# Weight remainders, modulation rows and column products around a second feed-forward layer: who does them, and when

**Profiler page.** How to read it: one execution, slowest core, us unless ns; L and a number is a source line. 1 busy time by engine, 2 the same in 40 slices (tenths; PEclk the granted TensorE clock), 3 DMA queues, 4 the chain that set the end, 5 groups by cost and what they waited for, 6 DMA issues and landing times.

```text
span 1179.7 us, 22137 instructions
## 1 busy us (share of the span) xinstructions
PE 1054.5 (89%) x9609; PEld 893.6 (76%) x9622; DVE 484.7 (41%) x720; ACT 472.9 (40%) x638; POOL 461.6 (39%) x106
## 2 busy tenths in 40 slices
PE   7999999999999998999999999999999876556655
PEld 5899889899889987999788988998978643333333
DVE  2053331011027584432536878887342632121213
ACT  5454355545556753122254344356542421111112
POOL 4878747887870315103063344433753000000000
PEclk9999999999999999999999999998999897877788
DMA  9755564565553440002038888777427669999994
GB/s 356 240 179 179 178 197 144 186 203 178 181 175 110 145 159 2 4 4 64 12 126 334 306 319 326 276 267 267 159 92 275 246 247 421 421 421 422 422 422 182
DMA packets 99129, 260.93 MB, mean 221 GB/s; under 512 B 6368, under 2 KB 61024, under 8 KB 83184
## 3 DMA queue, kind: packets, MB, share of 16 engines
q1 hardware_dynamic: 93728, 249.78, 57.8%
q10 hardware_dynamic: 5328, 10.09, 2.5%
HBM read 258.80 MB, written 1.05 MB: 220 GB/s over the span
## 4 chain that ended last, share of the span: by engine, by line
PE 61%; issue 13%; DMA 13%; DVE 5%; POOL 4%; ACT 2%; SPq 1%; POOLq 0%; DVEq 0%; ACTq 0%
PE ps L1890 13%; PE ps L1891 13%; PE ps L1892 13%; DMA w_e<-in_w_expert_up 13%; POOL wlo L581 4%; PE ps L2645 4%; PE ps L1968 2%; PE ps L2252 2%; PE ps L2261 2%; PE ps L2265 1%; SPq L516 1%; ACT arena L644 1%; PE ps L2360 1%; PE ps L2067 1%; PE ps L2362 1%
## 5 line engine op out<-in xcount | busy, mean ns | idle before, releaser
L581 POOL TENSOR_TENSOR wlo<-raw,whi 128x2048 fp32r<-128x2048 f32 x93 | 438.8, 4730 | 408.9 <-ACT whi L634 392.3
L634 ACT ACTIVATE whi<-raw 128x2048 fp32r<-128x2048 f32 x116 | 220.2, 1910 | 59.0 <-DMA raw<-in_ffn_w 38.7
L1890 PE MATMUL ps<-Hh,whi 128*128 128x256 f32 x832 | 239.3, 288 | 4.8 <-POOL wlo L581 4.8
L1892 PE MATMUL ps<-Hh,wlo 128*128 128x256 f32 x832 | 237.0, 285 | 0.0
L1891 PE MATMUL ps<-Hl,whi 128*128 128x256 f32 x832 | 237.0, 285 | 0.0
L1890 PEld LDWEIGHTS ps<-Hh,whi 128*128 128x128 f32 x832 | 161.4, 194 | 8.7 <-POOL wlo L581 6.5
L1891 PEld LDWEIGHTS ps<-Hl,whi 128*128 128x128 f32 x832 | 161.4, 194 | 0.8 <-issue 0.2
L1892 PEld LDWEIGHTS ps<-Hh,wlo 128*128 128x128 f32 x832 | 161.2, 194 | 0.0
L2645 PE MATMUL ps<-w_e,arena 128*32 128x256 f32 x896 | 76.2, 476 | 71.9 <-DMA w_e<-in_w_expert_up 68.3
L2645 PEld LDWEIGHTS ps<-w_e,arena 128*32 128x32 f32 x896 | 37.2, 136 | 104.4 <-DMA w_e<-in_w_expert_up 71.7
L1890 PE MATMUL ps<-whi,Fh 128*128 128x512 f32 x256 | 99.8, 390 | 0.0
(11 more groups left out here) (392 smaller groups left out, 1777.7 us busy)
## 6 DMA issues: line engine op xcount, KB each, us to landing
raw<-in_ffn_w SPq DMA_DIRECT2D x64, 1024.0 KB, 5.6
w_e<-in_w_expert_up SPq DMA_DIRECT2D x32, 1024.0 KB, 17.9
w_e<-in_w_expert_down SPq DMA_DIRECT2D x32, 1024.0 KB, 18.6
arena<-in_w_ada SPq DMA_DIRECT2D x24, 1024.0 KB, 11.0
w_e<-in_w_expert_gate SPq DMA_DIRECT2D x24, 1024.0 KB, 23.1
raw<-in_sgu_w_in SPq DMA_DIRECT2D x16, 1024.0 KB, 6.4
raw<-in_rwkv_w_rkv SPq DMA_DIRECT2D x12, 1024.0 KB, 5.1
raw<-in_sgu_w_out SPq DMA_DIRECT2D x8, 1024.0 KB, 5.0
```

The lines of the kernel that those rows point to most:

```text
L581: pool.tensor_tensor(wlo[n % RING][:, :], raw[n % RING][:, :], whi[n % RING][:, :].bitcast(F32), ALU.subtract).then_inc(lo_done, 1)
L634: act.activation(whi[n % RING][:, :], raw[n % RING][:, :], ACT.Copy).then_inc(hi_done, 1)
L1890: pe.matmul(o, sh, mh, start=start, stop=False, skip_group_check=True)
L1892: return pe.matmul(o, sl, mh, start=False, stop=stop, skip_group_check=True)
```

**Old kernel.**

| | value |
|---|---|
| profiled execution, us | 1181.48 |
| its span, us | 1179.7 |
| TensorE busy, share of the span | 89% |
| VectorE busy | 484.7 us (41%) |
| GpSimd busy | 461.6 us (39%) |
| chain that ended last: PE; issue; DMA; DVE; POOL | 61%; 13%; 13%; 5%; 4% |
| granted clock, 735 to 740 us | 0.50 |
| granted clock, 810 to 820 us | 0.50 |
| granted clock, 745 to 800 us, each 5 us | 1.00 |

**Task.**

```python
# block one (two layers), then block two (one layer); 256 tokens, width 1024
x = x + squared_relu_mlp(rmsnorm(x, norm_ffn_g[1]), ffn_w1[1], ffn_w2[1])   # second feed-forward
x = rmsnorm(x, final_norm_g)                                                # end of block one
mod = silu(c) @ w_ada + b_ada            # six sections of 1024
sh_m, sc_m, gt_m, sh_f, sc_f, gt_f = split(mod, 6)
h = rmsnorm(x, norm_mix_g_2) * (1 + sc_m) + sh_m                            # opening of the third mixer
proj = h @ w_in
```

**Modification.** VectorE takes over the remainders of the last two pieces of the mixer's output, of all 32 pieces of the feed-forward, and of the first piece of the next projection. The `w_ada` units are now pairs of sections of one k row, in the order (0,1), (3,4), (2,5), and the loads are issued one by one in the order in which VectorE uses them. The column products are made in groups of four behind each piece of rounds 3 and 6. In the opening, additions to `x`, scaling and squares are interleaved by halves of the tokens, the two gate products stand ahead of the transposes, and the second root of block one's norm comes last.

```diff
+        ADA = ((0, 1), (3, 4), (2, 5))
+
+        def modulation_rows(section):
+
+            at = [s_ for pair in ADA for s_ in pair].index(section)
+            return macc[:, D * at:D * (at + 1)]
...
-        BY_VECTOR = (MIX_OUT - MIX) // 2
+        BY_VECTOR = sorted([*range(MIX + 1, MIX_OUT, 2), *range(MIX_OUT + 2, IN2 + 1)])
...
+            def ffn1_load(r, j):
+
+                sp.wait_ge(*(low_of_round(r - 1, j) if r else low_of(FFN1 + j - RING)))
+                src = (ffn_w1[1][:, :, 512 * r + 256 * j:512 * r + 256 * (j + 1)] if j < 2 else
+                       ffn_w2[1][:, 4 * r + 2 * (j - 2):4 * r + 2 * (j - 1), :])
+                sp.dma_start(piece(raw, FFN1 + j, KT if j < 2 else 2), src).then_inc(raw_in[j], 16)
+
+            def ada_load(r, j):
+
+                sections, k = ADA[(3 * r + j) // KT], (3 * r + j) % KT
+                src = krows(a["w_ada_2"][0])[:, k, :].rearrange("p (s d) -> p s d", s=NMOD)
+                sp.wait_ge(sem("ada_used"), 3 * r + j + 1)
+                sp.dma_start(tiles(slot(8 + j), 2), src[:, sections[0]:sections[1] + 1:sections[1] - sections[0], :]
+                             ).then_inc(sem(f"ada_in{j}"), 16)
...
-            ffn1_loads(0)
-            ada_loads(0, 0)
-            with sp.Fori(0, 3) as i:
-                ffn1_loads(None, i, 1)
-                ada_loads(0, i, 1)
-            with sp.Fori(0, 4) as i:
-                ffn1_loads(None, i, 4)
-                ada_loads(1, i)
+            for j in range(4):
+                ffn1_load(0, j)
+            for j in range(3):
+                ffn1_load(1, j)
+            for j in range(3):
+                ada_load(0, j)
+            for r in range(1, ROUNDS):
+                ffn1_load(r, 3)
+                ada_load(r, 0)
+                for j in range(3):
+                    if r + 1 < ROUNDS:
+                        ffn1_load(r + 1, j)
+                    if j < 2:
+                        ada_load(r, j + 1)
...
-            with pool.Fori(FIRST["rwkv_o"] // RING, FFN1 // RING) as i:
-                for n in range(RING):
-                    lo(n, i)
-            with pool.Fori(FFN1 // RING, IN2 // RING) as i:
-                for n in (0, 2):
-                    lo(n, i)
-            lo(IN2)
+            for n in range(MIX_OUT, MIX_OUT + 2):
+                lo(n)
...
                 for t in range(TT):
                     act.wait_ge(x_part, 4 * 3 + 2 * t + 2)
-                    act.activation(tiles(slot(4), 2)[:, t, :], Xv[:, t, :], ACT.Square, scale=D ** -0.5,
+                    act.activation(tiles(slot(4), 2)[:, 0, :], Xv[:, t, :], ACT.Square, scale=D ** -0.5,
                                    accum_out=ss_first[:, t:t + 1]).then_inc(sem("norm_ss"), 1)
-                    act.wait_ge(sem("norm_ss"), TT * nth("f") + t - 1)
-                    act.activation(std_first[:, t:t + 1], ss_first[:, t:t + 1], ACT.Sqrt, bias=eps
+                    act.wait_ge(sem("scaled_x"), t + 1)
+                    act.activation(tiles(slot(4), 2)[:, 1, :], scaled_x[:, t, :], ACT.Square, scale=D ** -0.5,
+                                   accum_out=ss[:, t:t + 1]).then_inc(sem("norm_ss"), 1)
+                    act.wait_ge(sem("norm_ss"), first_sum(t) + 1)
+                    act.wait_ge(sem("eps_first"), t + 1)
+                    act.activation(std[:, t:t + 1], ss[:, t:t + 1], ACT.Sqrt, bias=eps_first[:, t:t + 1]
                                    ).then_inc(sem("norm_std"), 1)
                 for t in range(TT):
-                    act.wait_ge(sem("scaled_x"), t + 1)
-                    act.activation(tiles(slot(4), 2)[:, t, :], scaled_x[:, t, :], ACT.Square, scale=D ** -0.5,
-                                   accum_out=ss[:, t:t + 1]).then_inc(sem("norm_ss"), 1)
-                    act.wait_ge(sem("norm_ss"), TT * nth(4) + t - 1)
-                    act.wait_ge(sem("eps_first"), t + 1)
-                    act.activation(std[:, t:t + 1], ss[:, t:t + 1], ACT.Sqrt, bias=eps_first[:, t:t + 1]
+                    act.activation(std_first[:, t:t + 1], ss_first[:, t:t + 1], ACT.Sqrt, bias=eps
                                    ).then_inc(sem("norm_std"), 1)
                 act.wait_ge(sem("modcol"), 2)
...
+                def low(n):
+
+                    dve.wait_ge(hi_done, n + 1)
+                    dve.tensor_tensor(wlo[n % RING][:, :], raw[n % RING][:, :], whi[n % RING][:, :].bitcast(F32), ALU.subtract
                                       ).then_inc(lo_vector, 1)
 
-                def ada(half, i, j):
-
-                    at = 1 if j == 2 else 2 * half
+                def ada(r, j):
+
+                    unit = 3 * r + j
+                    at, k = unit // KT, unit % KT
                     section, buf = macc[:, SLOT * at:SLOT * (at + 1)], slot(8 + j)
-                    dve.wait_ge(sem(f"ada_in{j}"), i * 16 + 16)
-                    if isinstance(i, int):
-                        k = i if j == 2 else 2 * (i - 4 * half) + j
-                        factor, opens = cact[:, k:k + 1], k == 0
+                    dve.wait_ge(sem(f"ada_in{j}"), 16 * r + 16)
+                    if k == 0:
+                        ins = dve.tensor_scalar(section, buf, cact[:, k:k + 1], None, ALU.mult)
                     else:
-                        factor, opens = cact[:, bass.ds(i if j == 2 else i * 2 + (j - 8 * half), 1)], False
-                    if not opens:
-                        dve.wait_ge(sem("ada_used"), i * 3 + (j + 3))
-                    if opens:
-                        ins = dve.tensor_scalar(section, buf, factor, None, ALU.mult)
-                    else:
-                        ins = dve.scalar_tensor_tensor(section, buf, factor, section, ALU.mult, ALU.add)
+                        dve.wait_ge(sem("ada_used"), unit + 3)
+                        ins = dve.scalar_tensor_tensor(section, buf, cact[:, k:k + 1], section, ALU.mult, ALU.add)
                     ins.then_inc(sem("ada_used"), 1)
 
-                def step(i, half=0, last=False):
-                    squared(i, 0)
-                    if layer == 1:
-                        low(i, 3)
-                        ada(half, i, 0)
-                    squared(i, 1)
-                    if layer == 1:
-                        ada(half, i, 1)
-                        if not last:
-                            low(i, 1, 1)
-                        ada(half, i, 2)
+                def round_of_ffn1(r):
+
+                    following = FFN1 + 4 * (r + 1)
+                    squared(r, 0)
+                    low(FFN1 + 4 * r + 3)
+                    ada(r, 0)
+                    squared(r, 1)
+                    low(following)
+                    ada(r, 1)
+                    if following < IN2:
+                        low(following + 1)
+                    ada(r, 2)
+                    if following < IN2:
+                        low(following + 2)
                 if layer == 1:
-                    low(0, 1)
-                    step(0)
-                    with dve.Fori(1, 4) as i:
-                        step(i)
-                    step(4, 1)
-                    step(5, 1)
+                    low(FFN1 + 2)
+                    for r in range(6):
+                        round_of_ffn1(r)
                     modulation(0)
                     dve.tensor_copy(wf_both[:, :], zeros_bf[:, 0:1].to_broadcast([P, 2 * KT * FR])).then_inc(sem("wf_low"), 1)
-                    step(6, 1)
+                    round_of_ffn1(6)
+                    modulation(1)
                     dve.wait_ge(sem("wf_low"), 1)
                     for odd in range(2):
                         dve.wait_ge(sem("c_sigmoid"), 2 + odd)
                         dve.tensor_tensor(wf_part(1, odd), w_f, wf_part(0, odd).bitcast(F32), ALU.subtract
                                           ).then_inc(sem("wf_low"), 1)
-                    step(7, 1, True)
+                    round_of_ffn1(7)
                 else:
-                    step(0)
+                    squared(0, 0)
+                    squared(0, 1)
                     with dve.Fori(1, FFN // 512) as i:
-                        step(i)
-                add_to_x(f"ffn{layer}", FIRST["rwkv_k"] if layer == 0 else FIRST["in2"])
+                        squared(i, 0)
+                        squared(i, 1)
+                    add_to_x("ffn0", range(4), FIRST["rwkv_k"])
 
             def flat(t):
                 return t.rearrange("p k t -> p (k t)")
@@ -1508,13 +1496,15 @@
                     if q + 1 < 4:
                         gated(q + 1)
                     low(q)
-                add_to_x("rwkv_o", FIRST["ffn1"])
+                for n in (MIX_OUT + 2, MIX_OUT + 3, FFN1, FFN1 + 1):
+                    weight_low(n)
+                add_to_x("rwkv_o", range(4), FIRST["ffn1"])
...
-                do(dve.tensor_tensor(modcol[:, at:at + 2 * KT], ps[:, 7, at:at + 2 * KT],
+                do(dve.tensor_tensor(modcol[:, at:at + 2 * KT], ps[:, 7 - m, at:at + 2 * KT],
...
```

(91 more changed lines are left out.)

**Estimate beforehand.** The prediction took TensorE to bound the feed-forward's rounds, though not at its full pace. It summed 9 us in the rounds and 1.5 in the opening to some 10.5 us gained, giving 1170.5 us, range 1163 to 1178.

**After the run.** Run time went down by 0.89%.

The changed kernel takes 1171.38 us (median of seven runs, 1168.94 to 1176.04) against 1182.67 us for the kernel before (seven runs, 1178.42 to 1183.64): the medians lie 11.3 us apart, and the ratio is 0.9911 (95% interval 0.9893 to 0.9928), which is 10.5 us. The profiled span went from 1179.7 to 1171.0 us.

The account below looks back on a forecast made before the run.

Parts of the forecast that it names:

- About 9 us in the rounds are waiting for GpSimd and slow clock, and come back since GpSimd leaves: Rounds 0 to 7: of 14.3 us lost, about 9 are waits for GpSimd's remainders and half clock; nearly all return.
- VectorE can carry it, 19.0 of 22.4 us a round: Rounds: four remainders, three modulation units and four hidden-half operations take VectorE 19.0 us against 22.4, with GpSimd idle.
- Each block of 16 column products costs about 5.5 us, between 7.54 us at half clock and half of that: Rounds 3 and 6: the first block's 5.5 us stay; the second block, from the opening, costs about 5.5 in round 6.
- The opening becomes VectorE's and ScalarE's chain, about 5.5 us, and 5.5 us are gained, with 1 to 2 more by the clock: Opening: a 5.5 us chain with gate products inside it gains 3 plus 2.5 us; quicker transposes may add 1 to 2.
- The opening gains 1.5 us after the products' price is paid: Opening: 3 plus 2.5 us gained against 5.5 paid in round 6, perhaps 1 to 2 by clock; 1.5 us counted.
- The strongest way to end slower: Column products in eight places: clock falls for 5 us behind each, eight times 2.5, 20 us, time about 1190 us.

**Why the prediction was right or wrong.**

The time was forecast at 1170.5 us (1163 to 1178) and came out at 1171.38. The total was right, in part by luck: one step had the wrong reason, and one term was off twice, in opposite directions.

**The main cause.** TensorE no longer waits for late remainders during the feed-forward's rounds, and it waits less in the opening of the mixer. The region from the second mixer's output to the first product of the projection lost 11.33 us: 10.6 us of waits and slow clock went from the rounds, 7.4 us of that were spent on the 16 column products that moved into the seventh round, the opening gave 7.66, and 0.5 came ahead of the rounds. By experiment: with GpSimd making half of the feed-forward's remainders again and the loads in the old order, together, the kernel took 1177.67 us and the rounds grew by 5.54 us; with only the old order of the opening it took 1175.20 us and the opening grew by 4.90. Those two are measured, each by itself; a kernel with both undone wasn't run. Moving the second 16 products is no cause: with them back in the opening the kernel took 1170.78 us, the seventh round was 7.38 us shorter and the opening 7.35 longer.

**About 9 us in the rounds are waiting for GpSimd and slow clock, and come back since GpSimd leaves.** The size held (10.6), the reason held only in part, and this step failed as it was put. GpSimd's leaving isn't needed: with GpSimd making 16 of the 32 remainders again, and the loads in the new order, the kernel took 1170.83 us and the seven rounds grew by 0.48 us. Nor is the new load order needed: with the old one and VectorE alone it took 1172.12 us. Only with both undone do the waits come back. The chain has three links: GpSimd stretches VectorE's modulation unit from 2.35 to 6.7 us; the load queue waits in program order at the load that this unit frees, with the next weights behind it; the late weights' remainder then falls to GpSimd, at 4.6 us instead of 2.3. The change cut two links where one would do. The waits of the kernel before already had the second link, ScalarE's for weights, beside TensorE's for GpSimd (us, times, longest, between 600 and 850 us):

```profile
ACT whi L634 <- DMA raw<-in_ffn_w: 38.7, 21, 5.0
...
PE ps L1890 <- POOL wlo L581: 4.8, 4, 2.0
```

The prediction read only the last wait of that chain.

Of the 10.6 us, 5.54 are the size of what those two undone together bring back. That isn't a match round by round: the first and the third round lost 2.0 and 1.3 us then, where the kernel before had lost 3.8 and 1.3, but the second and sixth lost 1.3 and 1.0 where it had lost nothing, and the fourth and seventh nothing where it had lost 1.7 and 0.8. So the mechanism is shown, and its exact share in the kernel before is not. Another 3.0 us are the round with the first 16 column products: 29.05 us with all 16 in a row, 26.07 with groups of four.

```profile
732.31 4.58 PE L2067 MATMUL ps<-cst,arena 128*128 128x1 f32 x32
```

In a row they took 4.58 us, and the granted clock was 0.50 from 735 to 740 us; in groups they took 3.8 and it stayed at 1.00. That the grouping did it wasn't run by itself, as these products also moved by one round. In the first round TensorE was idle for 2.0 us before and for 1.7 with the two undone together, and only before did the clock fall behind it (0.74 from 640 to 645 us). Why is open.

**VectorE can carry it, 19.0 of 22.4 us a round.** Right. Remainders took 2.29 us each and units 2.35, VectorE was busy for 18.4 us of the second round's 22.42, and TensorE was busy without a gap from 620 to 805 us.

**Each block of 16 column products costs about 5.5 us, between 7.54 us at half clock and half of that.** This term was wrong for both blocks, and by luck the two errors cancelled: 3.65 and 7.38 us, 11.03 together against 11. The 7.54 us weren't the clock's doing. Before, the clock fell to 0.50 only from 810 us on, with the products running from 807.04 to 814.58. With them back in the opening they took 7.54 us again, though the clock fell only at about 802 us, 5 us after they began; and in the seventh round, at 1.00 throughout, the four groups took 1.95, 1.95, 1.83 and 1.84 us, 7.6 together. What sets the price there is that the products of the fourth and fifth section read every eighth column as weights. Reading adjacent ones brought a group to 0.95 us, the round to 26.08 and the kernel to 1167.32 us, with the same number of products. The Trainium skill, page "SBUF — State Buffer", section "Door 1: The DMA port swizzle", has a note that each access which crosses to a new 16-byte line pays a penalty. A stride of eight float32 is 32 bytes, and the longer groups here, 1.95 us against 0.95, agree with that note. The first block reads adjacent columns, and there the clock does count: its weight loads took 192 ns at 1.00 and 333 ns at 0.50, while the strided ones took 312 to 336 ns at either.

**The opening becomes VectorE's and ScalarE's chain, about 5.5 us, and 5.5 us are gained, with 1 to 2 more by the clock.** Right: the transposes began 5.0 us after the feed-forward's end, and the 7.66 us measured lie just above 6.5 to 7.5. TensorE's clock stayed at 1.00 from 805 to 820 us, where it had been 0.50 from 810 to 820, and the transposes took 4.3 us instead of 5.9.

**The opening gains 1.5 us after the products' price is paid.** It was 0.3 us, 7.66 gained against 7.38 paid; the 1.2 us too much made up for most of the 1.6 us by which the rounds gave more than forecast. That moving the products would about pay for itself was right in the kernel as it stands. Against the old opening it would have lost, by subtraction: there their leaving was worth at most 2.76 us, and the seventh round paid 7.38. The forecast lost nothing by this because the opening's own order was worth 4.9.

**The strongest way to end slower**, the clock falling behind each of eight groups, didn't happen: every stretch of 5 us from 615 to 805 us has a granted clock of 1.00.

**What to carry to other kernels.**

Follow a wait on TensorE back through every engine: here its last link (a slow remainder) was 4.8 us, the one before it (weights that came late because an in-order load queue stood at another stream's buffer) was 38.7 us, and of the 5.54 us that the two links cost together here, cutting either one left at most 0.5. Before moving work off a stretch, price it where it goes, by rows at the layout that it reads, and don't read a slow row as a slow clock without a second row at the other level. In an opening where TensorE waits for a short chain of other engines, put its independent products into that gap, not behind it: together with the interleaving this was 4.9 us of 11.3.

**What the runs showed of the hardware that was not expected.**

- One-column float32 products with every eighth column as weights took 7.54 us for 16 where the granted clock was 0.50 for the last 4.6 us of them, and 1.83 to 1.95 us for four at 1.00: the clock's level doesn't show in them. With adjacent columns it does: the mean record of a weight load was 191 ns at 1.00, against 332 with the stride, and 333 ns at 0.50.
- While 16 products with adjacent columns ran in a row (732.31 to 736.89 us) the granted clock fell, at about 735 us, and was 0.50 until 740 and 0.84 in the next 5 us; groups of 0.95 or 1.95 us between full pieces left it at 1.00.
- VectorE with two SBUF inputs stood still for as long as GpSimd's instruction ran: 6.7 us for a unit of 2.35.
- The first product of the second mixer's output, with nothing changed ahead of it, started between 584.47 and 588.31 us in the eight profiled kernels. A difference of spans from one profile each can be off by nearly 4 us; the region measured from that product on was the same within 0.6 us for the changed kernel and the three variants that cost nothing.
